# A diffusion backbone layer on one core: w_ada's blocks 6 to 10 in idle raw slots, roots spread into a bank of their own, vector rows turned behind half of x

**Profile.** The page is one execution under the profiler, slowest core; times in us unless marked ns, Lnnn a source line. Parts: engine busy times, 40 slices in busy tenths (PEclk is TensorE's granted clock), DMA queues, the critical chain, the costliest instruction groups (busy, mean ns, idle before and its releaser), DMA issues.

```text
span 1815.3 us, 25245 instructions
## 1 busy us (share of the span) xinstructions
PE 1764.5 (97%) x9791; PEld 1503.9 (83%) x9791; DVE 1284.5 (71%) x1999; ACT 915.4 (50%) x1297; POOL 0.2 (0%) x4
## 2 busy tenths in 40 slices
PE   7999999999999999999889989999999999999997
PEld 3667989898989898988789878888888888888886
DVE  5876979796979796979985575555555555555755
ACT  5776635353645454545455554444444444445544
POOL 0000000000000000000000000000000000000000
PEclk9999999999999999999999999999999999999999
DMA  8987745554444554445657556777767777666553
GB/s 292 300 276 240 220 152 151 153 167 134 152 140 143 153 179 130 151 138 142 216 193 263 186 152 212 229 231 224 227 215 237 222 227 227 218 195 195 190 195 128
DMA packets 203737, 353.84 MB, mean 195 GB/s; under 512 B 17953, under 2 KB 116578, under 8 KB 202594
## 3 DMA queue, kind: packets, MB, share of 16 engines
q1 hardware_dynamic: 203426, 352.18, 61.8%
q10 hardware_dynamic: 192, 0.05, 0.0%
HBM read 350.06 MB, written 2.11 MB: 194 GB/s over the span
## 4 chain that ended last, share of the span: by engine, by line
PE 86%; DVE 9%; issue 2%; ACT 2%; DMA 1%; ACTq 0%; SPq 0%; DVEq 0%
PE bank L1476 9%; PE bank L1478 9%; PE bank L1477 9%; PE bank L1342 7%; PE bank L1343 7%; PE bank L1344 7%; PE bank L1359 3%; PE bank L1360 3%; PE bank L1361 3%; PE bank L1496 3%; PE bank L1497 3%; PE bank L1498 3%; PE score L1558 2%; PE score L1496 1%; PE score L1497 1%
## 5 line engine op out<-in xcount | busy, mean ns | idle before, releaser
L842 DVE TENSOR_TENSOR rawlo<-raw,whi 128x1024 fp32r<-128x1024 f32 x456 | 556.4, 1223 | 378.5 <-ACT whi L510 377.8
L510 ACT ACTIVATE whi<-raw 128x1024 fp32r<-128x1024 f32 x456 | 481.1, 1058 | 596.2 <-PE bank L1478 240.6
L1342 PE MATMUL bank<-ahi,whi 128*128 128x256 f32 (+1 forms) x976 | 333.4, 342 | 10.7 <-DVE rawlo L842 10.5
L1343 PE MATMUL bank<-alo,whi 128*128 128x256 f32 (+1 forms) x976 | 325.8, 334 | 0.0
L1344 PE MATMUL bank<-ahi,rawlo 128*128 128x256 f32 (+1 forms) x976 | 325.7, 334 | 0.0
L1476 PE MATMUL bank<-whi,ahi 128*128 128x512 f32 x704 | 275.9, 392 | 1.8 <-DVE alo L1188 1.8
L1478 PE MATMUL bank<-whi,alo 128*128 128x512 f32 x704 | 274.6, 390 | 0.0
L1477 PE MATMUL bank<-rawlo,ahi 128*128 128x512 f32 x704 | 274.5, 390 | 0.0
L1342 PEld LDWEIGHTS bank<-ahi,whi 128*128 128x128 f32 x976 | 185.4, 190 | 31.7 <-DVE rawlo L842 10.2
L1344 PEld LDWEIGHTS bank<-ahi,rawlo 128*128 128x128 f32 x976 | 185.2, 190 | 18.4
L1343 PEld LDWEIGHTS bank<-alo,whi 128*128 128x128 f32 x976 | 185.5, 190 | 17.3
(11 more groups left out here) (233 smaller groups left out, 2487.8 us busy)
## 6 DMA issues: line engine op xcount, KB each, us to landing
raw<-in_w_ada_dram SPq DMA_DIRECT2D x128, 512.0 KB, 4.1
raw<-in_ffn_w_gate_dram SPq DMA_DIRECT2D x88, 512.0 KB, 3.7
raw<-in_ffn_w_up_dram SPq DMA_DIRECT2D x88, 512.0 KB, 3.7
raw<-in_ffn_w_down_dram SPq DMA_DIRECT2D x88, 512.0 KB, 4.5
raw<-in_hg_w_in_dram SPq DMA_DIRECT2D x128, 256.0 KB, 4.0
raw<-in_hg_w_f_dram SPq DMA_DIRECT2D x128, 256.0 KB, 4.0
work<-in_w_ada_dram SPq DMA_DIRECT2D x66, 256.0 KB, 5.2
raw<-in_hg_w_in_dram SPq DMA_DIRECT2D x32, 512.0 KB, 4.8
```

The source lines that it names most:

```text
L510: act.activation(whi[:, ck % SPL, :], raw[:, q % RAW, :], ACT.Copy).then_inc(s_hi, 1)
L842: dve.tensor_tensor(low(ck), raw[:, SEQ["w", ck] % RAW, :], whi[:, ck % SPL, :].bitcast(F32), ALU.subtract).then_inc(s_lo, 1)
L1342: pe.matmul(dst, w, ah, start=start, stop=False, skip_group_check=True)
L1343: pe.matmul(dst, w, al, start=False, stop=False, skip_group_check=True)
```

**Old kernel.**

| what | before |
|---|---|
| median of three runs | 1816.38 us (1814.8 to 1819.74) |
| profiled execution, its span | 1817.04 us, 1815.3 us |
| TensorE, VectorE, ScalarE busy | 97%, 71%, 50% |
| granted TensorE clock, mean | 0.994 |
| rounding of a w_ada block (L533), mean | 1050 ns |
| remainder of a w_ada block (L858), mean | 1.22 us |
| bytes from HBM, mean rate | 350.06 MB, 194 GB/s |
| SyncE's waits at L394 until 60 us | 9.6 us for matmuls of blocks in ob, 10.6 us for those in mx |

**Task.**

```python
m_lat = jnp.split(silu(c) @ w_ada + b_ada, 6, axis=-1)      # w_ada is 2048 x 12288
m_ctx = jnp.split(silu(c_ctx) @ w_ada + b_ada, 6, axis=-1)
a_lat = rms_norm(x, norm_mix) * (1 + m_lat[1]) + m_lat[0]
a_ctx = rms_norm(ctx, norm_mix) * (1 + m_ctx[1]) + m_ctx[0]
y = hgrn2_mixer(a_ctx, a_lat, lower_bounds, w_in, w_f, o_norm, w_o)
h = x + m_lat[2] * y
h = h + m_lat[5] * swiglu(rms_norm(h, norm_ffn) * (1 + m_lat[4]) + m_lat[3])
out = rms_norm(h, final_norm)
```

**Modification.** Five of the seven raw slots (2 to 6) first take w_ada's blocks 6 to 10; chunks that come into those slots wait until the block has been used. Later blocks go on in the six slots. The roots are spread into the bank mx in place of bank[2], without waiting for x's evacuation, and block 8, the first to write mx, waits until they have been read. The vector rows are turned, and copied by VectorE, after group 7 of the 16 groups of x.

```diff
+def mod_place(n):
+    return n if n < MRAW + RAW - 2 else (n - MRAW - RAW + 2) % MRAW
+def mod_landed(n):
+    return 32 if n < MRAW + RAW - 2 else 32 * ((n - MRAW - RAW + 2) // MRAW + 2)
...
+        dslot += [raw[:, i, :] for i in range(2, RAW)]
+        dlow += [rawlo[:, i, :] for i in range(2, RAW)]
...
             def slot_free(kind, n):
...
+                elif q >= 2:
+                    sp.wait_ge(s_du, MRAW + q - 1)
...
             def load_mod(n):
-                if n >= MRAW:
+                if n >= 2 * MRAW + RAW - 2:
                     sp.wait_ge(s_du, n - MRAW + 1)
+                elif n >= MRAW + RAW - 2:
+                    sp.wait_ge(s_du, n - MRAW - RAW + 3)
...
-                    sp.dma_start(dslot[n % MRAW][:, m * 512:(m + 1) * 512].rearrange("p (k n) -> p k n", k=2),
+                    sp.dma_start(dslot[mod_place(n)][:, m * 512:(m + 1) * 512].rearrange("p (k n) -> p k n", k=2),
...
             act.wait_ge(s_ms, 1)
-            act.activation(rstd[:, :], bank[2][:, :], ACT.Copy).then_inc(s_rs, 1)
+            act.activation(rstd[:, :], mx[:, :], ACT.Copy).then_inc(s_rs, 1)
...
-            dve.wait_ge(s_vecT, 1)
-            dve.tensor_copy(vec[:, :], score[:, 1, 0:VROWS]).then_inc(s_vec, 1)
-            dve.tensor_copy(bias[:, :], score[:, 1, 128:224]).then_inc(s_vec, 1)
-            dve.wait_ge(s_vec, 2)
-            lg = vec[:, R_LB:R_LB + KD]
-            dve.tensor_tensor(lbt[:, 0, :], lg, lg, ALU.subtract).then_inc(s_lb, 1)
             for i in range(KD):
...
+                if i == 7:
+                    dve.wait_ge(s_vecT, 1)
+                    dve.tensor_copy(vec[:, :], score[:, 1, 0:VROWS]).then_inc(s_vec, 1)
+                    dve.tensor_copy(bias[:, :], score[:, 1, 128:224]).then_inc(s_vec, 1)
+                    dve.wait_ge(s_vec, 2)
+                    lg = vec[:, R_LB:R_LB + KD]
+                    dve.tensor_tensor(lbt[:, 0, :], lg, lg, ALU.subtract).then_inc(s_lb, 1)
...
+            if n == 8:
+                pe.wait_ge(s_rs, 7)
...
-            pe.wait_ge(s_vrow, 16 * 6)
-            pe.transpose(score[:, 1, 0:VROWS], vrow[0:VROWS, :], ident[0:VROWS, 0:VROWS])
-            pe.transpose(score[:, 1, 128:224], brow[0:96, :], ident[0:96, 0:96]).then_inc(s_vecT, 1)
...
             for i in range(KD):
                 turn_x(i)
+                if i == 7:
+                    pe.wait_ge(s_vrow, 16 * 6)
+                    pe.transpose(score[:, 1, 0:VROWS], vrow[0:VROWS, :], ident[0:VROWS, 0:VROWS])
+                    pe.transpose(score[:, 1, 128:224], brow[0:96, :], ident[0:96, 0:96]).then_inc(s_vecT, 1)
             pe.wait_ge(s_one, 1)
             pe.wait_ge(s_rs, 6)
-            pe.wait_ge(s_xe, KD)
-            pe.matmul(bank[2][:, :], ones[:, :], zt[:, 0, 0, :], start=True, stop=True).then_inc(s_ms, 1)
+            pe.matmul(mx[:, :], ones[:, :], zt[:, 0, 0, :], start=True, stop=True).then_inc(s_ms, 1)
```

More of the change, by code:

```diff
@@ L187, in build @@
                  + [arena[:, 4 * D + 2 * P + i * CW:4 * D + 2 * P + (i + 1) * CW] for i in range(3)])
-        dlow = ([over(f"dlow{i}", "work", KD * TT + i * CW, [P, CW]) for i in range(3)]
-                + [over(f"dlow{i + 3}", "arena", 4 * D + 2 * P + i * CW, [P, CW]) for i in range(3)])
+        dlow = ([over(f"dlow{i}", "work", KD * TT + i * CW, [P, CW])[:, :] for i in range(3)]
+                + [over(f"dlow{i + 3}", "arena", 4 * D + 2 * P + i * CW, [P, CW])[:, :] for i in range(3)])
+        dslot += [raw[:, i, :] for i in range(2, RAW)]
+        dlow += [rawlo[:, i, :] for i in range(2, RAW)]
         mhi = [over("mhi0", "zt", 2 * TT, [P, CW]), over("mhi1", "aacc", 0, [P, CW]), over("mhi2", "zt", 0, [P, CW])]
@@ L231, in build @@
         s_keep = sem("keep_and_masks_in")
-        s_dir = [sem(f"mod_block_in{i}") for i in range(MRAW)]
+        s_dir = [sem(f"mod_block_in{i}") for i in range(MRAW + RAW - 2)]
         s_du = sem("mod_block_used")
@@ L388, in load_mod @@
             def load_mod(n):
-                if n >= MRAW:
+                if n >= 2 * MRAW + RAW - 2:
                     sp.wait_ge(s_du, n - MRAW + 1)
+                elif n >= MRAW + RAW - 2:
+                    sp.wait_ge(s_du, n - MRAW - RAW + 3)
                 e, j = divmod(n, 8)
                 for m in range(2):
-                    sp.dma_start(dslot[n % MRAW][:, m * 512:(m + 1) * 512].rearrange("p (k n) -> p k n", k=2),
-                                 wmod[:, 2 * j:2 * j + 2, m * D + e * 256:m * D + (e + 1) * 256]).then_inc(s_dir[n % MRAW], 16)
+                    sp.dma_start(dslot[mod_place(n)][:, m * 512:(m + 1) * 512].rearrange("p (k n) -> p k n", k=2),
+                                 wmod[:, 2 * j:2 * j + 2, m * D + e * 256:m * D + (e + 1) * 256]).then_inc(s_dir[mod_place(n)], 16)
             sp.dma_start(brow[0:96, :], b_ada[0].rearrange("(k p) -> k p", p=P)).then_inc(s_vrow, 16)
@@ L527, in mod_hi @@
                 j = SPLIT_MOD.index(n)
-                act.wait_ge(s_dir[n % MRAW], 32 * (n // MRAW + 1))
+                act.wait_ge(s_dir[mod_place(n)], mod_landed(n))
                 if j >= MHI:
@@ L532, in mod_hi @@
                     act.wait_ge(s_ms, 1)
-                act.activation(mhi[j % MHI][:, :], dslot[n % MRAW], ACT.Copy).then_inc(s_mh, 1)
+                act.activation(mhi[j % MHI][:, :], dslot[mod_place(n)], ACT.Copy).then_inc(s_mh, 1)
             def mod_rows(e):
@@ L857, in mod_lo @@
                 dve.wait_ge(s_mh, j + 1)
-                dve.tensor_tensor(dlow[n % MRAW][:, :], dslot[n % MRAW], mhi[j % MHI][:, :].bitcast(F32),
+                dve.tensor_tensor(dlow[mod_place(n)], dslot[mod_place(n)], mhi[j % MHI][:, :].bitcast(F32),
                                   ALU.subtract).then_inc(s_ml, 1)
@@ L1279, in mod_block @@
                 pe.wait_ge(s_c4, 3)
+            if n == 8:
+                pe.wait_ge(s_rs, 7)
             if j == 0 and e >= 2:
                 pe.wait_ge(s_md, 3 * e - 1)
-            w = dslot[n % MRAW].rearrange("p (s k n) -> p s k n", s=2, k=2)
+            w = dslot[mod_place(n)].rearrange("p (s k n) -> p s k n", s=2, k=2)
             if mod_direct(n):
-                pe.wait_ge(s_dir[n % MRAW], 32 * (n // MRAW + 1))
+                pe.wait_ge(s_dir[mod_place(n)], mod_landed(n))
             else:
@@ L1287, in mod_block @@
                 pe.wait_ge(s_ml, i + 1)
-                wl = dlow[n % MRAW][:, :].rearrange("p (s k n) -> p s k n", s=2, k=2)
+                wl = dlow[mod_place(n)].rearrange("p (s k n) -> p s k n", s=2, k=2)
                 wh = mhi[i % MHI][:, :].rearrange("p (s k n) -> p s k n", s=2, k=2)
```

**Forecast.** After the first 40 us the kernel was taken as one long chain on TensorE, busy 97% of the span, so an earlier start reaches the end whole: 1816.4 - 7.5 = 1808.9 us, range 1805.5 to 1813.0.

**Effect.** The edit hardly moved the run time (-0.23%).

| what | before | after |
|---|---|---|
| median of 18 runs | 1817.54 us (1814.58 to 1820.8) | 1813.03 us (1810.8 to 1815.13) |
| ratio | | 0.9977 (95% interval 0.9970 to 0.9983) |
| profiled execution, its span | 1817.04 us, 1815.3 us | 1810.8 us, 1809.0 us |
| TensorE busy | 97% | 97% |
| granted TensorE clock, mean | 0.994 | 0.996 |

The kernel is faster by 0.23%: 1817.54 x (1 - 0.9977) = 4.2 us, by the interval 3.1 to 5.5. The spans of the two profiled executions differ by 6.3 us, more than that; the profiled execution of after is the fastest of its 18.

The account below looks back on a forecast made before the run.

Parts of the forecast that it names:

- the base: Time of the kernel before from which the forecast subtracts its gain: 1816.4 us.
- earlier roots: Matmul spreading the roots, in its own bank, waits only for ScalarE's identities, ready at 18.5: 2.9 us earlier than 21.46.
- later vector rows: At x's start, vector rows turned behind half of x: turns begin about 1.7 us earlier.
- the lead at the first pair's rows: First pair's rows, turned at 40.30 us before, come 7 to 8.3 us earlier.
- The near end: TensorE through block 8 in the changed kernel at 33.2 us, or 32.0 if its clock stays up.
- The far end: First pair's rows in the kernel before, read from its profile as turned at 40.30 us.
- The order of the two limits: At block 8, its data is ready at 30.9 us and TensorE gets there later.
- The transfers' pause: Queues idle from about 22.6 us until block 0 is used; about 350 GB/s again only from 33 on.
- The evacuations of x: The 16 evacuations, with VectorE's three small copies (0.65 us) among them, end near 20.0 us in place of 21.3.
- The lead is carried whole: After the start, each chunk step takes 9.2 us and needs 7.5 us of transfers, so the lead isn't eaten.
- The feared exposure of one more rounding and remainder per period: Slot order shifts: 2.3 us more per 18.3 us period, 16 us over seven against 7.5 gained: 1825 us; slower 0.04.

**Why the prediction was wrong.**

The prediction was 1808.9 us, 1805.5 to 1813.0, a gain of 7.5 us; measured were 1813.03 us and a gain of 4.2 us (3.1 to 5.5). The direction was right, the size was not. Of the 4.1 us between forecast and time, 1.1 lie in the base: 1816.4 was the median of three runs, and over 18 it is 1817.54. The rest, 3.0, is the gain.

**The main cause of the gain.** w_ada's blocks 6 to 10 no longer wait for block 0 to be used, so the transfers run without the pause that began at 22.5 us, and block 8, which ends the wait for the first pair's modulation, lands at 30.8 us (31.8 in a second execution) in place of 33.5 to 36.2. With the raw slots changed alone, roots and vector rows as before, the kernel took 1812.21 us, 0.9972 (0.9961 to 0.9982) of before: the whole gain. The earlier roots and the later vector rows add nothing to it that these runs resolve, though with them alone, all blocks in the six slots, the kernel took 1814.49 us, 0.9988 (0.9979 to 0.9997).

**The step that was mis-sized: the lead at the first pair's rows.** I put it at 7 to 8.3 us: from 40.30 to 32.0 or 33.2. Measured were 5.9 us against the first profile of before (40.30 to 34.36), and 2.6 to 2.9 us against two further executions of it. Both ends were off.

The near end was 34.36 (35.33 in a second execution of the changed kernel), not 32.0 to 33.2. I had block 8 in place by 28.6 us, counting 512 KB each 1.5 us from 22.6, where the transfer view has its last bytes before the pause; I took these for the landing of block 5. In the changed kernel block 4 was waited for until 22.57 and block 6 until 25.58, two steps of 1.5 us, so the count began one block too early: block 6 was expected at 24.1. And on the way there is one further slip: from chunk 0 to block 8 it took 2.3 us in this trace, and in the second one 3.0 us from block 7 to chunk 0. The Trainium skill, page "DMA: Bandwidth & Descriptors", section "Why a DMA increments its semaphore by 16 and not by 1", says that a transfer runs on up to 16 engines that finish independently, and that only the full count of the semaphore means that all its data has landed. No row here shows which engine was last, so the cause of the slips stays open.

The far end, 40.30, was read from one execution, the latest of three. In it the granted clock was 0.67 from 20 to 25 us; the roots and blocks 0 and 1 took 6.3 us (1.79 + 4.49). In two more executions of the same kernel the clock was 1.00 there, these took 4.6 us (1.10 + 3.53 in the one), the freed slot came earlier, and the rows were turned at 36.99 and 37.28. I had seen that the changed kernel might keep its clock up, but not asked whether the kernel before might, too. The Trainium skill, page "TensorE: Matmul & The Clock Gate", section "What's actually happening", says that the number of slow matmuls at the start of one and the same kernel differs from run to run. The trace shows the like behind a pause at 20 us, with granted clocks of 0.67 and 1.00 in one stretch of one kernel.

**The order of the two limits.** I took TensorE to be later at block 8 (at 32.3, or 31.1 with its clock up) than the block itself (rounded and split at 30.9). It was the other way: TensorE was there at 31.3, and stood 1.98 us until 33.27. So the earlier roots, predicted at 2.9 us and measured at 2.4 us (19.07 against 21.46), were handed back as that wait. With the raw slots alone the roots came at 21.5 and the rows were turned at 34.6; with the whole change at 34.4.

**The steps that held.** The transfers' pause went as described, though before the change the rate was back near 350 GB/s only from 36 us on (303 and 333 GB/s from 33 to 36), not from 33. The evacuations of x end at 19.8 (expected near 20.0), and the roots start behind ScalarE's identities. The lead is carried whole: from the first pair's rows to the last pair's it is 124.6 to 124.9 us in the three executions of before and the two of after alike. The feared exposure of one more rounding and remainder per period isn't there: from the second pair's rows to the last pair's, after takes 110.3 us (48.8 to 159.1) and before 110.3 us (54.9 to 165.2).

**What stays open.** Against the two early starts of before (161.8 and 161.9 at the last pair's rows) the two profiles of after (159.1 and 160.0) lead by 1.8 to 2.8 us, against the late start (165.2) by 5.2 to 6.1. The timed gain of 4.2 us lies between. What follows takes 1649.9 to 1652.5 us in all profiled executions, so the median span of 29 timed runs of before, 1815.1 us, puts their last pair's rows at 162.6 to 165.2 by estimate. So the two early starts are not shown to be the usual ones. They were taken on another chip than those 29 runs, one execution each; whether the chip or the single execution makes the start early, and how often the clock falls there, was not measured.

**What to carry to other kernels.**

Where a slot is freed late, look whether the transfers stand still for it, and lend the next blocks any buffer that is not needed yet: here that alone gave 0.28% (0.18 to 0.39). Where transfers are counted off by their bytes, check the count against a row that waits for a landing: the last bytes in a transfer view and the landing of the block they were taken for lay one block, 1.5 us, apart here. Two gains on one stretch don't add up where one is the time of an engine and the other that of its data: the later of the two sets the end, and the other turns into a wait. Before an early stretch of one trace is priced, look at the granted clock in it, and if it is low, count the stretch at full clock as well; a difference of some microseconds between two single profiles may be one of executions.

**What was not expected of the hardware.**

A stretch at half clock behind a pause of 1.8 us was followed by a delay well above TensorE's own slower work in it. With 0.67 granted from 20 to 25 us, the roots and blocks 0 and 1 took 1.7 us longer than in an execution of the same kernel with 1.00 (6.3 against 4.6 us; their starts lie 0.06 us apart). The pause itself, 1.82 us in the one and 1.83 us in the other, was the same; the clock fell in one and not in the other. The rows that depend on the transfers behind were turned 3.0 us later (40.30 against 37.28). SyncE, which waits until block 0 has freed its slot, issued again 1.7 us later (26.05 against 24.34); the flight of block 8's second transfer began 1.8 us later (31.11 against 29.28) and took 0.6 us longer (5.09 against 4.51). The last 0.6 us are a second fall of the clock (0.88 granted from 35 to 40 us in place of 1.00): TensorE waited 2.41 us for block 8 in place of 1.84, and its four matmuls took 1.71 us in place of 1.10.
